# Three reorderings in a one-layer hybrid decoder kernel: an earlier ranking, earlier diagonals, and small loads on another queue

**Trace summary.** How to read it: one execution, slowest core, us unless ns; L and a number is a source line. 1 busy time by engine, 2 the same in 40 slices (tenths; PEclk the granted TensorE clock), 3 DMA queues, 4 the chain that set the end, 5 groups by cost and what they waited for, 6 DMA issues and landing times.

```text
span 2421.6 us, 25086 instructions
## 1 busy us (share of the span) xinstructions
PE 2124.4 (88%) x8612; PEld 1435.9 (59%) x8612; DVE 1447.5 (60%) x2069; ACT 512.9 (21%) x1024; POOL 764.6 (32%) x766
## 2 busy tenths in 40 slices
PE   4899999999999899989988878887887778888987
PEld 3788888888999899878633333333333333333333
DVE  5834655547886646668665566656666766566343
ACT  1011331333333323322211111111111222111110
POOL 0000010100110000004666555544454555454661
PEclk8899999999999999999988898888988888889998
DMA  9975675764996746677999999999999999999995
GB/s 334 386 245 187 222 236 174 252 200 162 351 363 247 241 139 227 208 252 292 417 421 422 421 422 422 422 422 422 422 421 422 422 422 422 422 422 421 421 422 227
DMA packets 216148, 809.71 MB, mean 334 GB/s; under 512 B 24824, under 2 KB 45968, under 8 KB 149520
## 3 DMA queue, kind: packets, MB, share of 16 engines
q0 software_dynamic: 92160, 604.02, 61.3%
q1 hardware_dynamic: 123920, 204.77, 24.7%
HBM read 806.64 MB, written 2.10 MB: 334 GB/s over the span
## 4 chain that ended last, share of the span: by engine, by line
PE 50%; DMA 18%; DVE 15%; issue 7%; POOL 7%; ACT 1%; SPq 1%; DVEq 0%; POOLq 0%; ACTq 0%
PE ps L549 50%; DMA front<-in_peer_u,arena 14%; DVE front L1717 3%; DVE arena L1717 2%; DMA arena<-in_peer_u,arena 2%; POOL front L500 2%; POOL arena L492 1%; POOL arena L500 1%; DMA front<-in_w_ada 1%; DVE arena L1272 1%; POOL front L492 1%; SPq L336 1%; POOL arena L480 1%; DVE arena L1621 1%; DVE arena L1624 1%
## 5 line engine op out<-in xcount | busy, mean ns | idle before, releaser
L549 PE MATMUL ps<-arena 128*128 128x512 f32 (+4 forms) x2190 | 663.0, 457 | 137.7 <-ACT arena L1100 99.9
L549 PE MATMUL ps<-front,arena 128*128 128x512 f32 (+1 forms) x1344 | 635.7, 632 | 114.7 <-ACT arena L1100 114.7
L549 PEld LDWEIGHTS ps<-arena 128*128 128x128 f32 (+1 forms) x2190 | 390.9, 206 | 398.3 <-issue 254.4
L549 PEld LDWEIGHTS ps<-front,arena 128*128 128x128 f32 x1344 | 274.4, 207 | 471.2 <-issue 354.1
L1717 DVE CUSTOM_DVE_ANT_0 arena<-arena 128x2048 f32<-128x2048 f32 x120 | 274.2, 2293 | 271.8 <-DMA arena<-in_peer_u,arena 271.2
L549 PE MATMUL ps<-arena,front 128*128 128x256 f32 (+1 forms) x1888 | 423.1, 383 | 8.7 <-DVE front L1499 4.9
L549 PEld LDWEIGHTS ps<-arena,front 128*128 128x128 f32 x1888 | 361.5, 196 | 61.0 <-DVE front L1499 5.0
L1717 DVE CUSTOM_DVE_ANT_0 front<-front,arena 128x2048 f32<-128x2048 f32 x120 | 274.1, 2293 | 192.7 <-DMA front<-in_peer_u,arena 191.6
L1420 DVE TENSOR_TENSOR split_ring<-front,split_pada 128x2048 fp32r<-128x2048 f32 x72 | 165.0, 2291 | 127.5 <-ACT split_pada L1008 127.2
L1088 ACT ACTIVATE arena<-arena 128x4 f32<-128x4 f32 x64 | 13.3, 207 | 974.8 <-DVE arena L1697 974.8
L451 POOL DMA_DIRECT2D arena<-in_w_ada x64 | 34.0, 532 | 513.0 <-DVEq L1337 201.6
(11 more groups left out here) (239 smaller groups left out, 2222.4 us busy)
## 6 DMA issues: line engine op xcount, KB each, us to landing
front<-in_w_in SPq DMA_DIRECT2D x68, 1024.0 KB, 7.0
arena<-in_w_ada POOLq DMA_DIRECT2D x128, 512.0 KB, 6.1
front<-in_w_ada SPq DMA_DIRECT2D x64, 512.0 KB, 7.9
front<-in_w_rnn_out SPq DMA_DIRECT2D x16, 1024.0 KB, 5.9
front<-in_w_mla_out SPq DMA_DIRECT2D x16, 1024.0 KB, 5.0
front<-in_w_o SPq DMA_DIRECT2D x16, 1024.0 KB, 5.1
front<-in_peer_wq SPq DMA_DIRECT2D x13, 1024.0 KB, 5.9
arena<-in_w_ukv SPq DMA_DIRECT2D x16, 512.0 KB, 5.9
```

The costliest lines, as they stand in the source:

```text
L549: return pe.matmul(o, l, r, start=start, stop=stop, skip_group_check=True, **k)
```

**Timings so far.**

- median of 3 runs: 2422.02 us (2420.61 to 2423.61)
- the profiled execution: 2423.27 us, span 2421.6 us
- busy: TensorE, VectorE, ScalarE, GpSimd: 2124.4, 1447.5, 512.9, 764.6 us
- memory moved: 809.71 MB, mean 334 GB/s
- of it by GpSimd's gathers: 604.02 MB
- memory rate in slices 20 to 39 of 40 (expert layer): 417 to 422 GB/s
- share of the DMA engines busy, 1120 to 1130, 1130 to 1140, 1140 to 1150 us: 1.01, 0.05, 0.71
- ranking of head 1 on VectorE: 1120.29 to 1130.46 us
- VectorE's wait ahead of the third dot product (1103.75 us): 3.23 us
- memory rate from 12 to 40 us: mostly 385 to 400 GB/s
- TensorE in the chain that ended last: without a gap from 136.92 to 1043.75 us, in expert rounds now and then

**Computes.**

```python
mod = silu(c) @ w_ada + b_ada                  # 6 x 2048 columns; w_ada is 2048 x 12288
h = x * (1.0 + sc1) + sh1                      # mixers, first layer norm ... then
# expert layer, 8 heads of 16 chosen experts out of 16384
q = (ut @ w_q).reshape(T, PEER_HEADS, 2, D_KEY // 2)
s = jnp.einsum('thpd,pnd->thpn', q, sub_keys)
top_s, top_i = lax.top_k(s, PEER_TOPK)         # the ranking: 16 of 128, twice,
cand_s = top_s[:, :, 0, :, None] + top_s[:, :, 1, None, :]
best_s, best_j = lax.top_k(cand_s.reshape(T, PEER_HEADS, PEER_TOPK * PEER_TOPK), PEER_TOPK)  # and 16 of 256
g = jax.nn.softmax(best_s, axis=-1)
act = jax.nn.gelu(jnp.einsum('cd,chkd->chk', xc, jnp.take(expert_u, ic, axis=0))) * gc
y = jnp.einsum('chk,chkd->cd', act, jnp.take(expert_v, ic, axis=0))
```

**Change tried.** Ten loads of parameters and the one of positions (eleven DMA issues) go from the sync engine's block to the head of the scalar engine's. In the first round, head 1 is ranked after the second dot product instead of after the eighth, and ScalarE takes the exponentials of its gates ahead of the first weighing. In the last round the diagonals of experts 8 to 11 are built before the last weighing instead of after it.

```diff
         @block.sync
-            sp.dma_start(cst, t["cst"]).then_inc(in_cst, 16)
-            for o, n in ((0, "c"), (16, "q_norm_g"), (20, "kv_norm_g")):
-                r = rows[n]
-                sp.dma_start(arena[o:o + r.shape[0], W + 9344:W + 9472], r).then_inc(in_par, 16)
-            sp.dma_start(arena[0:64, W + 9216:W + 9344], conv_rows).then_inc(in_par, 16)
-            for i, n in enumerate(("conv_b", "b_rg_a", "b_rg_x", "rg_lambda")):
-                sp.dma_start(arena[64 + 16 * i:80 + 16 * i, W + 9216:W + 9344], rows[n]).then_inc(in_par, 16)
-            sp.dma_start(stC, rows["b_ada"]).then_inc(in_par, 16)
-            pos = t["positions"]
-            sp.dma_start(pt[0].bitcast(I32), bass.AP(pos.tensor, pos.offset, [[0, P], [1, S]])).then_inc(in_pos, 16)
             sp.dma_start(xin[:, :, :], t["x"][0].rearrange("(t p) c -> p t c", p=P)).then_inc(in_x, 16)
...
         @block.scalar
             A = act.activation
+            act.dma_start(cst, t["cst"]).then_inc(in_cst, 16)
...
+            act.dma_start(pt[0].bitcast(I32), bass.AP(pos.tensor, pos.offset, [[0, P], [1, S]])).then_inc(in_pos, 16)
             act.wait_ge(cols_ok, 1)
...
             stage_scores(0, 1)
+            gate_exp(0, 1)
             weigh(0, 0, 0)
             query(1)
             weigh(0, 0, 1)
-            gate_exp(0, 1)
             scores_out(1)
...
             diagonals(last, 1)
+            diagonals(last, 2)
             weigh(last, 0, 3)
-            diagonals(last, 2)
             diagonals(last, 3)
...
                 if e % GROUP == GROUP - 1:
                     gelu_of(0, q)
-                if e == 2 * GROUP - 1:
+                if e == 1:
                     topk(1)
```

More of the change, by code:

```diff
@@ L900, in _ @@
             A = act.activation
+            act.dma_start(cst, t["cst"]).then_inc(in_cst, 16)
+            for o, n in ((0, "c"), (16, "q_norm_g"), (20, "kv_norm_g")):
+                r = rows[n]
+                act.dma_start(arena[o:o + r.shape[0], W + 9344:W + 9472], r).then_inc(in_par, 16)
+            act.dma_start(arena[0:64, W + 9216:W + 9344], conv_rows).then_inc(in_par, 16)
+            for i, n in enumerate(("conv_b", "b_rg_a", "b_rg_x", "rg_lambda")):
+                act.dma_start(arena[64 + 16 * i:80 + 16 * i, W + 9216:W + 9344], rows[n]).then_inc(in_par, 16)
+            act.dma_start(stC, rows["b_ada"]).then_inc(in_par, 16)
+            pos = t["positions"]
+            act.dma_start(pt[0].bitcast(I32), bass.AP(pos.tensor, pos.offset, [[0, P], [1, S]])).then_inc(in_pos, 16)
             act.wait_ge(cols_ok, 1)
```

**Estimate beforehand.** It took each of three places to be bound by something else: the load stream at the start, gathers waiting in the middle, TensorE's wait for diagonals at the end. 2422.0 - 3.8 - 4.5 - 6.2 = 2407.5 us, between 2402 and 2414.

**Outcome.** About level: a run takes 0.47% less time than it did.

The changed kernel took 2411.23 us (median of 5 runs, 2409.43 to 2412.74) beside 2423.48 us for the kernel before (5 runs, 2420.61 to 2423.61): 12.25 us less, ratio 0.9953, 95% interval 0.9938 to 0.9967. The forecast was 2407.5 us, between 2402 and 2414. The busy times (TensorE 2119.5 us, VectorE 1446.2, ScalarE 510.6, GpSimd 771.4), the bytes (809.71 MB) and the gathers' full rate (422 GB/s) are nearly as before; the time comes out of the three places. One execution of the kernel before, beside the last two experiments, took 3001.91 us at a lower granted clock (0.65) and is left out of their ratios.

A forecast was written before the change was run, and what follows sets the result against it.

The forecast's parts named there:

- The loads: Start: small loads through the other queue let x start 5.2 us earlier, less some 1.5 us beside x; 3.8 us off.
- The ranking: Middle: head 1 ranked after the second dot product, the eleventh ends about 5.4 us earlier, the gather hole shrinks; 4.5 us off.
- The diagonals: End: diagonals ready near 2361 us remove TensorE's 3.40 us wait and eight slow matmuls; 6.4 us, counted as 6.2.
- The way to the other side: Earlier ranking opens a new gather hole, slow small loads delay w_ada: about 2426 us; within 0.2% 0.04, slower 0.02.

The follow-up runs named there:

- the last two experiments: The changed kernel without the GpSimd copy of four row numbers ahead of four value gathers, 2409.69 us; and the changed kernel again, unedited, 2411.08 us.

**Why the prediction was right in sum, and wrong in two of its terms.**

The kernel became 12.25 us faster (2423.48 to 2411.23 us) because three stretches were cut in which the leading stream stood still. Read from eight profiled executions (before, changed, changed again, and five kernels with parts of the change or a variation of it), by the means of those with and without each part: the earlier start of the loads brings 4.4 us (the first layer norm starts at 1043.58 instead of 1047.95 us), the earlier ranking 2.9 us (1306.96 instead of 1309.88 us from there to the last head's third weighing, in executions where a copy on GpSimd comes late, as below), the earlier diagonals 4.7 us (59.2 instead of 63.9 us from there to the end). That makes 12.0 us. In timed runs each part alone was faster than the kernel before too: the loads by 3.4 us (interval 1.0 to 5.6), the ranking by 4.0 us (1.5 to 6.1), the diagonals by 4.8 us (3.1 to 8.5), 12.1 us together. The forecast was a gain of 14.5 us in the same three places, 2.25 us too much. The time itself came out 3.7 us above the forecast of 2407.5 us; the other 1.5 us are the kernel before, whose median was 2422.02 us in the three runs that the forecast started from and 2423.48 us in five.

**The loads: right.** The step was that x starts 5.2 us earlier, that the small tensors beside it cost 1.5 us of that, and that TensorE's unbroken work until 1047 us keeps the rest, 3.8 us. x was issued 5.18 us earlier. The first accumulation of w_ada began 3.7 us earlier in the two kernels first compared and 3.9 us as the mean of eight executions (14.37 against 18.30 us), the layer norm 3.3 and 4.4 us. Executions whose code is the same up to there differ by up to 3 us, so that the 4.4 us does not part from the 3.8. The small tensors did come late (the first transpose at 11.40 instead of 6.99 us), but still ahead of w_ada. The Trainium skill, "DMA: Bandwidth & Descriptors", section "Issuing engines are not separate DMA queues", says that issuing from several engines saves only the sequencer's time, as the transfers share the same DMA engines. The trace agrees: of the 5.18 us of issuing that were saved, 3.7 to 3.9 us reach the accumulation, and 1.3 to 1.5 us are lost again. The 0.65 MB that now travel beside x would take 1.7 us at 387 GB/s, by the forecast's own figures; it had put down 1.5.

**The ranking: the direction right, the size wrong.** The change ranks the second head after two dot products instead of eight. The step was that the eleventh dot product, whose slot a gather waits for, ends 5.4 us earlier, that TensorE restarts 1.9 us earlier and gets about as much again from the clock, and that 4.5 us of gain remain. Counted from the layer norm, the dot product ended 5.1 us earlier, TensorE restarted 1.9 us earlier, its next 32 matmuls took 8.94 instead of 10.59 us, and it freed the first value slots 3.6 us earlier. So the term was too large by its own working: 1.9 us and as much again are 3.8 us, and no row stood for the other 0.7 us. The stream of gathers was 4.1 us ahead when it came to these slots.

What the forecast missed besides is the link from the freed slot to the gather: GpSimd first copies four row numbers, and in the changed kernel that copy starts 0.02 us behind a dot product on VectorE instead of 0.04 us ahead of one. It takes 2.31 us instead of 0.19, the gather goes out late, and the stream runs dry in part (busy share 0.86 and 0.89 in two windows of 4 us that had been full). In the three executions where the copy came second the stream lost 0.6 to 1.0 MB of its lead there, which at 422 GB/s is 1.3 to 2.3 us. With some of TensorE's earlier work left out, the slots were freed at the same time (144.50 us after the layer norm as against 144.49), but the copy came 0.21 us ahead of the dot product, took 0.18 us, and the stream lost 0.1 MB: the late copy, and not the moment at which the slots come free, makes the gap. Why the dot product came later in that run is not shown. With the copy taken out alone, the gather went out at the release and nothing was lost; in that execution the dot product started 0.23 us behind the release, so a copy would have come first there as well. In the means of the executions the ranking brings 2.9 us with the late copy and 4.0 us without it (1306.56 to 1307.45 us in three, 1305.77 and 1305.99 us in two), so the collision costs about 1.1 us at the end of the kernel. The timed runs agree without proving it: 2411.08 us with the copy and 2409.69 us without it, with intervals that overlap.

The Trainium skill, "SBUF — State Buffer", section "Who interferes with whom", says that a VectorE instruction with two inputs in SBUF contends with a GpSimd instruction that reads SBUF, and that the order of issue decides who blocks. For the copy the traces agree: it took 0.18 to 0.19 us when it came first, and when it came second it lasted to about the end of the dot product (1.91 us when it was 0.43 us behind, 2.21 us at 0.14 us, 2.31 us at 0.02 us).

**The diagonals: the mechanism right, the wait not gone.** The change builds the diagonal matrices of experts 8 to 11 of the last round one step earlier. The step was that the value rows of expert 8 "should have landed by 2376", so that TensorE's 3.40 us wait and the half-rate stretch behind it both vanish, 6.2 us. The diagonals were ready, but TensorE then waited 1.90 us for those value rows (2.09 us with the diagonals moved alone). At 422 GB/s one gather of 1 MB (1.05 million bytes) lands per 2.49 us: in the kernel before, the last dot product ahead of them started at 2374.48 us, when its rows had just landed, so the next rows could not be there before about 2377.0 us, and TensorE was ready at 2375.6. That was to be read from the trace before. The half-rate stretch did vanish in every execution with the change (3.70 us instead of 6.46 for eight matmuls), so 4.7 us were gained: 2.0 us of wait (TensorE restarts 19.4 instead of 21.4 us after the third weighing) and 2.7 us of clock.

**The way to the other side did not come.** The case against the change was that the earlier ranking holds up the next dot products and the gathers into their slots, and that the small loads, now slow, hold up w_ada: a new hole as large as the old one. The third dot product did start 6.9 us later, counted from the layer norm, and the ninth gather waited 5.45 us. But some gathers were still under way (the busy share fell to 0.68 for 4 us), and the stream fell back by 1.1 MB (2.6 us) only, while the gap of some 10 us behind it closed. The accumulation of w_ada was not held up.

**What to carry to other kernels.**

When a stream of transfers leads, look for the instructions that stand between a freed buffer and the next issue, however short they are: moved a few hundredths of a microsecond they can fall behind an instruction of another engine and take ten times as long. It matters only where the stream has nothing queued: over 50 such copies come late in every execution here, the kernel before included, and most of them fall where the DMA engines are full. When a wait is removed, the next one is not zero: read from the landing interval of the stream when the following operand can be there. Small loads ahead of a large one cost their issue time, so give them a queue of their own, if what waits for them is not the first to be needed. And add up a term's parts once more before it goes into the sum.

**What was not expected of the hardware.**

- A GpSimd copy of 128 x 4 words takes 0.18 to 0.25 us by itself. In each of the eight traces 52 to 57 of the 121 or 122 copies start inside a dot product of two 128 x 2048 operands on VectorE (2.29 us), and all but a few of these end 0.03 to 0.08 us behind it, so that one takes up to 2.32 us.
- The GpSimd instruction that issues a gather behaves likewise. It takes 0.93 to 0.96 us where a dot product starts during it, and mostly 1.9 to 3.06 us, to 0.8 us behind the dot product's end, where it starts inside one.
- After a wait TensorE ran at half rate (granted clock 0.50 from 2379 to 2383 us in the kernel before, which is 1.2 of 2.4 GHz) in some executions and not in others, and not by the length of the wait alone. Two kernels of equal code in this stretch waited 3.53 and 3.71 us; the eight matmuls behind took 6.34 us in the first and 3.67 us in the second. Waits of 1.33, 1.35, 1.90, 2.09 and 2.42 us all left the full clock at that place. Near 1170 us a wait of 1.11 us left it, and waits of 3.01 us (granted clock 0.79 from 1174 to 1178 us in the kernel before) and of 8.79 us (0.50 from 1166 to 1170 us, with less work for TensorE) did not. A forecast that counts on such a stretch going away (here 2.7 us) counts on a mean.
- Up to the first layer norm the executions of the same code differ by up to 3 us: it starts at 1041.90 to 1044.95 us in the five with the earlier loads.
